# The order of ScalarE's and VectorE's work behind the first norm of each layer, and the place of one table load, in a two-layer hybrid model kernel

**Profiler page.** One profiled execution on the slowest core, in us unless ns is written; L12 is line 12 of the kernel. 1 busy time (PEld: TensorE's weight loads), 2 busy tenths in 40 slices (PEclk: granted clock), 3 DMA queues, 4 the chain that ended last, 5 costly groups with the idle time before them and its releaser, 6 DMA issues.

```text
span 1425.3 us, 22982 instructions
## 1 busy us (share of the span) xinstructions
PE 1346.8 (94%) x8268; PEld 1076.9 (76%) x8268; DVE 946.7 (66%) x1394; ACT 841.9 (59%) x1034; POOL 448.7 (31%) x198
## 2 busy tenths in 40 slices
PE   6998989999989999999899989999999899999996
PEld 5677878767868787878675768787778687878785
DVE  6385564331479999999781945544224799999997
ACT  6443226554568788777753422265644687878775
POOL 6456455438600000000073663564376000000000
PEclk9999999999999999999999999999999999999999
DMA  9327203324749999999643161043158599999992
GB/s 317 139 84 211 65 32 126 100 78 163 280 158 383 362 374 331 377 328 366 224 140 133 59 195 62 32 136 109 63 174 274 176 383 334 384 316 378 329 371 105
DMA packets 149194, 308.30 MB, mean 216 GB/s; under 512 B 15572, under 2 KB 20924, under 8 KB 148976
## 3 DMA queue, kind: packets, MB, share of 16 engines
q1 hardware_dynamic: 147408, 300.83, 60.2%
q0 software_dynamic: 1696, 6.29, 1.3%
HBM read 303.42 MB, written 3.67 MB: 215 GB/s over the span
## 4 chain that ended last, share of the span: by engine, by line
PE 78%; DVE 8%; ACT 4%; POOL 4%; issue 4%; DMA 1%; DVEq 0%; ACTq 0%; SPq 0%
PE PS L1292 12%; PE PS L1294 11%; PE PS L1293 11%; PE PS L818 9%; PE PS L820 8%; PE PS L819 8%; POOL wl L720 3%; PE PS L985 3%; DVE arena L1744 3%; PE PS L779 2%; PE PS L855 2%; ACT wh L1415 1%; PE PS L1074 1%; PE PS L964 1%; DVE wl L2167 1%
## 5 line engine op out<-in xcount | busy, mean ns | idle before, releaser
L720 POOL TENSOR_TENSOR wl<-ring,wh 128x1024 fp32r<-128x1024 f32 x160 | 386.7, 2429 | 350.9 <-ACT wh L1415 350.7
L1415 ACT ACTIVATE wh<-ring 128x1024 fp32r<-128x1024 f32 x160 | 169.2, 1060 | 192.3 <-PE PS L820 169.3
L2167 DVE TENSOR_TENSOR wl<-proj,wh 128x1024 fp32r<-128x1024 f32 x192 | 228.4, 1222 | 32.8 <-ACT wh L1616 27.8
L2167 DVE TENSOR_TENSOR wl<-ring,wh 128x1024 fp32r<-128x1024 f32 x192 | 231.1, 1222 | 19.4 <-ACT wh L1616 16.2
L818 PE MATMUL PS<-wh,hTh 128*128 128x512 f32 (+1 forms) x576 | 233.3, 405 | 7.7 <-ACTq L1340 4.9
L1616 ACT ACTIVATE wh<-ring 128x1024 fp32r<-128x1024 f32 x192 | 202.3, 1061 | 64.7 <-PE PS L1294 64.7
L1616 ACT ACTIVATE wh<-proj 128x1024 fp32r<-128x1024 f32 x192 | 199.6, 1059 | 49.1 <-PE PS L1294 41.8
L820 PE MATMUL PS<-wh,hTl 128*128 128x512 f32 (+1 forms) x576 | 223.1, 387 | 0.0
L819 PE MATMUL PS<-wl,hTh 128*128 128x512 f32 (+1 forms) x576 | 223.0, 387 | 0.0
L1292 PE MATMUL PS<-wh,hTh 128*128 128x512 f32 x512 | 203.7, 398 | 3.2 <-DVE wl L2167 3.0
L1294 PE MATMUL PS<-wh,hTl 128*128 128x512 f32 x512 | 200.0, 391 | 0.0
(11 more groups left out here) (281 smaller groups left out, 2054.8 us busy)
## 6 DMA issues: line engine op xcount, KB each, us to landing
proj<-in_expert_w_up SPq DMA_DIRECT2D x56, 1024.0 KB, 7.8
ring<-in_expert_w_gate SPq DMA_DIRECT2D x48, 1024.0 KB, 7.9
ring<-in_expert_w_down SPq DMA_DIRECT2D x40, 1024.0 KB, 7.6
ring<-in_w_in SPq DMA_DIRECT2D x36, 1024.0 KB, 5.2
ring<-in_w_gate SPq DMA_DIRECT2D x24, 1024.0 KB, 5.2
proj<-in_expert_w_down SPq DMA_DIRECT2D x24, 1024.0 KB, 8.1
proj<-in_expert_w_gate SPq DMA_DIRECT2D x16, 1024.0 KB, 7.7
ring<-in_w_out SPq DMA_DIRECT2D x8, 1024.0 KB, 5.2
```

The source lines that it names most:

```text
L720: pool.tensor_tensor(wl[:, p % HL, :], ring[:, slot, i * PIECE:(i + 1) * PIECE], wh[:, p % HL, :].bitcast(F32), ALU.subtract).then_inc(lo_ ...
L1415: act.activation(wh[:, p % HL, :], ring[:, slot, i * PIECE:(i + 1) * PIECE], ACT.Copy)\
L2167: return dve.tensor_tensor(pieces_of(wl[:, w, :], q), raw_piece(ex_, i, q), pieces_of(wh[:, w, :].bitcast(F32), q), ALU.subtract)
```

**Old kernel.**

- median of 3 runs: 1429.82 us
- lowest and highest: 1427.08 and 1433.13 us
- the profiled execution: 1427.08 us, span 1425.3 us
- mean granted TensorE clock: 0.992
- TensorE matmuls busy: 1346.8 us, 94% of the span
- VectorE, ScalarE, GpSimd busy: 946.7, 841.9, 448.7 us
- DMA: 308.30 MB, mean 216 GB/s
- chain of waits: TensorE 78%, VectorE 8%, ScalarE 4%, GpSimd 4%, issue 4%, DMA 1%

**Reference program.**

```python
for l in range(DEPTH):                      # DEPTH = 2, x is (1, 256, 1024), float32
    h = rmsnorm(x, norm_mix_g[l])
    proj = h @ w_in[l]                      # w_in[l] is 1024 x 4864
    ...
    # in rwkv7_time_mix(h, r_c, k_c, v_c, ...):
    dh = shift_prev(h) - h                  # the token before, minus this one
    xw = h + dh * mu_wag[0]                 # likewise xa, xg (and xv in layer 1)
    ... jnp.tanh(xw @ w1) @ w2 ...
    ...
# partial_rotary(q, positions): cos and sin of positions * inv_freq
```

**Patch.** In ScalarE's `norm`, the four steps "high, then round one piece" become: high of the first group, piece 0, high of the second, the whole copy of group 0, piece 1, high of the last two groups, the whole copy of group 2; pieces 2 and 3 follow behind it, by the call after `norm`. In layer 1, ScalarE rounds piece 0 before it waits for the norm's sum, instead of pieces 0 and 1 just before the first `high`. VectorE no longer makes all four `low` first, but `low` 0 and 1, then the whole copy and the differences of groups 0 and 1 with `low` 2 and 3 between. In layer 0, SyncE issues the rest of the constant table and the positions after load 2 and the low-rank weights, ahead of load 3, instead of after load 5.

```diff
@@ -657,7 +657,7 @@
                         lora_loads(layer)
-                    if n == 5 and layer == 0:
+                    if n == 2 and layer == 0:
                         sp.dma_start(tab[:, FIRST_COLS:], a["table"][:, FIRST_COLS:]).then_inc(table_in, 16)
                         sp.dma_start(pos_i[:], a["positions"].rearrange("a (t p) -> p (a t)", p=P),
                                      allow_slow_non_contiguous=True).then_inc(table_in, 16)
@@ -1369,6 +1369,8 @@
                     load_table(ACT.Sqrt)
                     act.wait_ge(x_in, 16)
                     step(act.activation(h_nat[:, 1, :], x[:, 1, :], ACT.Square, accum_out=ss[:, 1:2]))
+                elif kind != "final":
+                    hi_upto(layer, PLAN.blocks[layer][0][1] + 1)
                 act.wait_ge(ss_ready, n)
@@ -1397,12 +1399,13 @@
                 p0 = PLAN.blocks[layer][0][1]
-                if layer:
-                    hi_upto(layer, p0 + 2)
-                for i in range(4):
-                    high(i)
-                    hi_upto(layer, p0 + i + 1)
+                high(0)
+                hi_upto(layer, p0 + 1)
+                high(1)
                 whole(0)
+                hi_upto(layer, p0 + 2)
+                high(2)
+                high(3)
                 whole(2)
@@ -1809,11 +1812,13 @@
-                for i in range(4):
-                    low(i)
+                low(0)
+                low(1)
                 whole(1)
                 change(0)
+                low(2)
                 change(1)
+                low(3)
                 whole(3)
                 change(2)
                 change(3)
```

**Estimate beforehand.** TensorE was taken to set the pace, so only its start or gaps count. Layer 1 about 0, layer 0's piece 2 +0.3 and the table +2.5 us sum to +2.8 us: 1432.6 us, range 1427.5 to 1437.5.

**After the run.** Run time went up by 0.79%.

The changed kernel takes 1439.51 us (median of 6 runs, 1437.98 to 1441.14) against 1428.78 us for the kernel before (6 runs, 1427.08 to 1433.13): a ratio of 1.0079, 95% interval 1.005 to 1.0107, and 10.7 us between the medians. This ratio, like those of the experiments, is the recorded one; it is not the quotient of the two medians, which is 1.0075 here. The profiled execution took 1438.99 us with a span of 1437.2 us and a mean granted clock of 0.986; the one before had 1425.3 us and 0.992.

What follows compares the result with a forecast made beforehand.

Steps and rivals of the forecast that it cites:

- layer 1 comes out at about 0: Start of layer 1: about 0.4 us gained by rounding piece 0 under the norm, given back by later piece 2; net about 0.
- The early rounding: Layer 1, piece 0 rounded under the norm: TensorE's 0.80 us wait goes, worth only about 0.4 us at the low clock.
- The delay of piece 2 behind the whole copy: Layer 1: pieces 2 and 3 rounded behind whole copy 2; GpSimd's piece 2 done near 722.1 us, cancelling the gain.
- the table, +2.5 us: Layer 0: the table ahead of load 3 delays block 0's evacuation by 3.1 us; less 0.6 us room, TensorE waits +2.5 us.
- 0.6 us of room: Layer 0: block 0's evacuation done at 27.2 us, TensorE needing the bank at about 27.8 us.
- a light stretch of DMA: Layer 0: a light stretch near 20 us takes up part of the table's 3.7 us transfer, leaving about 3.1 us.
- the new orders by themselves: Layer 0: piece 2 ready near 22.6 us, TensorE wanting it at 22.3 us, so +0.3 us.
- VectorE's differences, done earlier: The earlier differences free VectorE sooner, which nobody waits for; no gain counted.

**Why the prediction was wrong.**

The prediction was 1432.6 us with a range up to 1437.5, 0.2% more than before; the kernel takes 1439.5 us against 1428.8, 0.8% more.

**The main cause.** The slowdown comes from two places at the starts of the layers, where TensorE waits for what feeds its first projection pieces. At the start of layer 0 the table, put ahead of the fourth weight load, makes that load land at 29.6 us instead of 25.4, and the second block of the projection begins 3.6 us later; this stretch is 3.7 us longer. At the start of layer 1 the early rounding of piece 0 and the new orders of ScalarE and VectorE together make the stretch from the norm's sum to the first low-rank product 30.0 us instead of 25.3, 4.8 us longer: TensorE's first piece begins 1.2 us later, and it then waits 1.35 us for piece 1 and 2.09 us for piece 2. With the table's move alone the kernel took 1434.3 us against 1430.2 (4.1 us, ratio 1.0039); with the table put back and the rest changed it took 1437.2 us against 1430.4 (6.7 us, ratio 1.0067), with those 30.0 us unchanged. So layer 1 is the larger part by its stretch and by the medians, though the intervals of the two ratios (1.0017 to 1.0062, 1.0037 to 1.0097) overlap.

**The step that failed: layer 1 comes out at about 0.** The forecast gained 0.4 us there by rounding piece 0 under the norm and gave it back by a later piece 2; the stretch grew by 4.8 us. The step held three errors.
- The early rounding was taken as free because ScalarE was idle there. But the rounding needs a release by TensorE's queue that comes only after the norm's sum: it began at 712.98 us, after 2.29 us of waiting, with the sum of squares at 712.25, and held back the square root by about 1.4 us. With this rounding alone added to the kernel before, TensorE's first piece began 8.6 us behind the norm's sum instead of 6.7.
- It started GpSimd beside VectorE's scaling of the rows, which then took 2.13 us instead of 0.48; the prediction had no term for this. With GpSimd held back until the scaling was done it took 0.48 us again, the stretch of layer 1 was 26.8 us instead of 30.0, and the kernel took 1436.2 us against 1430.2 (ratio 1.0039 instead of 1.0079, with intervals that just overlap).
- The delay of piece 2 behind the whole copy was seen, but it was set against a TensorE at the low clock, and its end was counted from a norm that was not late. The forecast had piece 2 ready at 722.1 us, 14.6 us behind the sum of squares, where TensorE had begun it before (in fact at 721.8). With the new orders alone it was ready 14.9 us behind the sum, so that part was right; but TensorE, at full clock from its first piece, was there 13.0 us behind it, waited 1.93 us, and the layer's start was 2.4 us longer. In the changed kernel, with the norm late as well, piece 2 was ready 17.2 us behind the sum, and TensorE waited 2.09 us for it. Piece 1, rounded behind a whole copy too, had no term; TensorE waited 1.35 us for it. With the roundings of pieces 2 and 3 moved ahead of that second copy the 2.09 us wait was gone and the layer's start took 26.4 us, the changed kernel's 30.0; of these 3.6 us, 1.9 are matmuls that no longer ran at the low clock.

**Why the two parts in layer 1 looked small apart.** The early rounding alone left the layer's start at 25.2 us and the kernel at 1431.9 us (ratio 1.0005). Its 1.9 us of delay were given back by the clock: TensorE, starting later, ran every projection matmul 0.23 us apart instead of the first nine or so at 0.43 (20.4 us of busy time instead of 22.5). That the delay is what let the clock rise first is likely, but one execution was profiled. With the new orders added, the changed kernel's TensorE started at full clock, waited twice, and then ran about eight matmuls at 0.43 us all the same (22.3 us of busy time), so nothing was given back. What the two parts do to each other can be read from ScalarE: with the orders alone it rounded piece 1 at 6.1 us and piece 2 at 11.3 us behind the sum of squares; in the changed kernel, behind the late norm, at 8.6 and 13.7 us. TensorE's first piece, with piece 0 ready early, came only 0.6 us later than with the orders alone (7.9 against 7.3 us), and so ran into both waits.

**The step that was mis-sized: the table, +2.5 us.** The mechanism was right in each link: the load later, ScalarE's piece 6 and the evacuation behind it, TensorE waiting for the bank, with 0.6 us of room. The load came 4.2 us later, not 3.1: it was issued 0.5 us later (18.57 instead of 18.03 us), and landed 11.05 us behind its issue instead of 7.4. These 3.7 us are the table's whole price at 380 GB/s; what was taken off for a light stretch of DMA was not there to be had. So 4.2 less the room of 0.6 gives 3.6 us, and the second block of the projection began 3.6 us later in the changed kernel and 3.8 us later with the table's move alone. In that last kernel TensorE waited 2.58 us for the bank, close to the forecast 2.5 by luck: it reached the bank about 1.2 us later than the forecast had it, having run more matmuls at the low clock. Behind the wait the clock was low once more, 1.5 us that the sum had no term for; the first stretch grew by 5.3 us, the time by 4.1. In the changed kernel the wait for piece 2 lies inside the table's delay and adds nothing to it, so there the stretch grew by 3.7 us.

**What held.** In layer 0 the new orders by themselves cost 0.3 us of waiting, as forecast (0.31 measured), and VectorE's differences, done earlier, helped nobody: no wait of TensorE for the mixed rows was there to be shortened. The size of that wait is partly luck, as it hangs on the clock. In the changed kernel it was 1.86 us, because in that execution TensorE was at full clock from its first piece and arrived at piece 2 sooner; with GpSimd held back in layer 1, so with the same code here, the clock was low at first and the wait was 0.16 us.

**What stays open.** Some 3.4 us of the 11.9 us between the two profiled executions lie in stages that the change doesn't touch, where the granted clock was lower (0.99 against 1.00 over the 370 us from the shift products of layer 1 to the first gather). The execution of before that was profiled had a mean clock of 0.992. Of 44 others of the same kernel 16 had 0.990 or more, with a median of 1426.6 us, and 26 had 0.984 to 0.989, with 1431.6 us. None of the 9 executions of the changed kernel was above 0.988, nor any of 26 of three kernels with the same new orders (orders alone, table put back, two roundings moved ahead); with the table alone, the early rounding alone and GpSimd held back it was 4 of 28. So the change seems to take away executions with the higher clock; in which stages, and by what, was not looked into. Against the 1431.6 us the changed kernel is 7.9 us slower, near the 8.5 us of the two stretches.

**What to carry to other kernels.**

Before work is moved into an engine's idle time, look at what ends that idle time: if the moved work needs the same release, or one that comes still later, it is put ahead of the critical step and not beside it. Ask also what the moved work will start on another engine, since a GpSimd instruction woken early can sit beside the one VectorE instruction that everything waits for. Here a transfer moved forward in a queue delayed the next one by its full time, so compare that with the time the consumer of the next one has to spare (4.2 us against 0.6).

**What the runs showed of the hardware.**

- VectorE's scaling of 128x512 elements from SBUF to SBUF took 0.48 to 0.49 us alone and 2.13 us when GpSimd's subtraction (2.34 us) had begun 0.50 us before it, in the changed kernel and again with the early rounding alone; it ended 0.29 us behind GpSimd's instruction (716.75 and 716.46 us). That looks like a wait for the other's end and not like a slowing in proportion, though 0.29 us is less than the 0.48 us it takes alone. In the Trainium skill, SBUF — State Buffer, section "Who interferes with whom", a `tensor_scalar` in a two-port mode and a GpSimd instruction contend for a shared pair of ports, which whoever issued first holds for its whole instruction. The trace agrees, with GpSimd first and 2.13 us against 0.48; that the scaling ran in such a mode is not shown by it.
- TensorE's clock often came down again after short waits. In the changed kernel's layer 0, matmuls ran 0.23 us apart from the first, there was a wait of 1.86 us, and about 1.2 us later they ran 0.43 us apart, for some eight matmuls; in layer 1 the same happened behind waits of 1.35 and 2.09 us. With the table's move alone the wait of 2.58 us was followed by about seven such matmuls, 1.5 us lost to the clock beside the wait. It did not always happen: with GpSimd held back, TensorE waited 0.65 and 2.08 us in layer 1 and its matmuls then ran 0.23 us apart, and so it did behind the changed kernel's wait of 1.46 us in layer 0. A delay ahead of a low stretch can cost nothing, as the early rounding alone showed (25.2 us against 25.3).
- One kernel's first stretch is no fixed number: the changed kernel and the one with GpSimd held back, the same in layer 0, took 22.0 and 24.2 us there, with matmuls at the low clock in one stretch in the first and in two in the second. Single stretches under 2 us apart were therefore read from their waits and not from their lengths.
